# An encoder layer with expert retrieval: 17 gathered accumulations stand in another stage

## The edit

The second front no longer has a visit after each odd unit of its loop (35 rounds, 17 of them odd), and the constant that counts the visits of the second front goes from 89 to 72. GpSimd gathers as many rows fewer before it comes to the second u pass, and the same total before the third tile. The 36 visits between the selections of the second sequence stay as they are in number. The steps of the second u pass from 184 on share out what is left of 256: 131 visits before, 148 after.

```diff
-FRONT_VISITS = 89
+FRONT_VISITS = 72
...
                     c = na_begins(q, n - 1)
                     if c is not None:
                         lo(q, C_RET_QK + c + AHEAD)
-                    visits(q * (n % 2))
```

## What the kernel has to compute

```python
def peer(h, w_q, sub_keys, u, v):
    ...
    def block(args):
        xt, e, g = args
        ue = u[e]
        a = jax.nn.gelu(jnp.einsum('td,tkd->tk', xt, ue))
        ve = v[e]
        return jnp.einsum('tk,tkd->td', g * a, ve)
```

## The kernel as it stood

| | |
|---|---|
| median of 3 runs | 2366.57 us (2355.88 to 2375.58) |
| profiled execution, its own time | 2367.54 us |
| its span in the trace | 2365.7 us |
| matrix products busy (PE) | 2278.4 us, 96% |
| VectorE busy (DVE) | 1774.7 us, 75% |
| GpSimd busy (POOL) | 1263.7 us, 53% |
| ScalarE busy (ACT) | 1047.1 us, 44% |
| moved by DMA | 604.58 MB, mean 256 GB/s |
| first units of the second front's attention | from 666.6 us |

### Its profile

One profiled execution on the slowest core, in us unless ns is written; L12 is line 12 of the kernel. 1 busy time (PEld: TensorE's weight loads), 2 busy tenths in 40 slices (PEclk: granted clock), 3 DMA queues, 4 the chain that ended last, 5 costly groups with the idle time before them and its releaser, 6 DMA issues.

```text
span 2365.7 us, 31440 instructions
## 1 busy us (share of the span) xinstructions
PE 2278.4 (96%) x11117; PEld 1900.2 (80%) x11117; DVE 1774.7 (75%) x3415; ACT 1047.1 (44%) x1783; POOL 1263.7 (53%) x884
## 2 busy tenths in 40 slices
PE   9989999999999889999999899999999999999998
PEld 8779877778876668887888788888888788888886
DVE  7764897364377787579999586685786688888887
ACT  5545444564234324243333375574673333333334
POOL 0002666000442645749887465375575588888860
PEclk9999999999999989999999999999999999999999
DMA  6636767677798665847666588989988999999995
GB/s 223 191 125 196 249 199 241 227 245 247 222 221 197 189 223 196 321 131 218 206 209 198 171 270 293 317 281 310 312 276 320 323 344 357 353 362 351 363 363 181
DMA packets 248780, 604.58 MB, mean 256 GB/s; under 512 B 36384, under 2 KB 102176, under 8 KB 247984
## 3 DMA queue, kind: packets, MB, share of 16 engines
q1 hardware_dynamic: 179616, 396.83, 50.9%
q0 software_dynamic: 67712, 201.61, 25.4%
q10 hardware_dynamic: 1296, 4.13, 0.5%
HBM read 527.22 MB, written 75.24 MB: 255 GB/s over the span
## 4 chain that ended last, share of the span: by engine, by line
PE 47%; DVE 11%; DMA 5%; POOL 2%; issue 1%; ACT 1%; SPq 0%; DVEq 0%; ACTq 0%
PE ps L1428 22%; PE ps L1388 16%; PE ps L1404 3%; PE ps L1110 3%; DMA raw<-in_experts 2%; DVE acc_odd L1990 1%; PE ps L1194 1%; DMA picked<-in_experts,vidx 1%; DVE acc L1990 1%; DMA raw_x<-in_experts 1%; DVE ti L1830 1%; POOL picked L620 1%; DVE ti L1841 1%; DVE one L1895 1%; DVE chosen L1921 1%
## 5 line engine op out<-in xcount | busy, mean ns | idle before, releaser
L620 POOL DMA_INDIRECT picked<-in_experts,vidx x384 | 480.8, 1252 | 605.8 <-issue 296.0
L625 POOL DMA_INDIRECT a_got<-acts,aidx x384 | 494.9, 1289 | 118.3 <-issue 109.2
L1388 PE MATMUL ps<-ht_hi,sp_hi 128*128 128x512 f32 x704 | 281.4, 400 | 0.0
L936 ACT ACTIVATE v_hi<-v_raw 128x1024 fp32r<-128x1024 f32 x128 | 135.8, 1061 | 320.6 <-PE ps L1428 313.5
L1388 PE MATMUL ps<-ht_lo,sp_hi 128*128 128x512 f32 x704 | 275.3, 391 | 0.0
L1990 DVE SCALAR_TENSOR_TENSOR acc<-picked,wts,acc 128x1024 f32<-128x1024 f32 x192 | 252.0, 1313 | 23.3 <-DMA picked<-in_experts,vidx 23.0
L1990 DVE SCALAR_TENSOR_TENSOR acc_odd<-picked,wts,acc_odd 128x1024 f32<-128x1024 f32 x189 | 255.5, 1352 | 15.9 <-DMA picked<-in_experts,vidx 15.8
L890 ACT ACTIVATE act_g<-ps 128x512 f32<-128x512 f32 x128 | 76.5, 598 | 352.2 <-PE ps L1388 352.2
L616 POOL TENSOR_TENSOR sp_lo<-raw,sp_hi 128x1024 fp32r<-128x1024 f32 x62 | 173.2, 2807 | 80.8 <-ACT sp_hi L882 80.3
L1482 DVE TENSOR_TENSOR sp_lo<-raw,sp_hi 128x1024 fp32r<-128x1024 f32 x104 | 126.1, 1223 | 120.4 <-ACT sp_hi L682 104.0
L2041 DVE TENSOR_TENSOR sp_lo<-raw,sp_hi 128x1024 fp32r<-128x1024 f32 x86 | 116.0, 1361 | 132.6 <-ACT sp_hi L882 132.1
(11 more groups left out here) (245 smaller groups left out, 5024.1 us busy)
## 6 DMA issues: line engine op xcount, KB each, us to landing
raw<-in_experts SPq DMA_DIRECT2D x216, 512.0 KB, 5.1
v_raw<-in_experts SPq DMA_DIRECT2D x128, 512.0 KB, 6.1
raw<-in_front SPq DMA_DIRECT2D x104, 512.0 KB, 4.4
acts<-act_g SPq DMA_DIRECT2D x192, 256.0 KB, 4.6
act_in<-acts SPq DMA_DIRECT2D x128, 192.0 KB, 6.1
raw_x<-in_experts SPq DMA_DIRECT2D x40, 512.0 KB
gates<-stage SPq DMA_DIRECT2D x16, 1024.0 KB, 9.2
g_in<-gates SPq DMA_DIRECT2D x128, 128.0 KB, 6.2
```

The costliest lines, as they stand in the source:

```text
L620: pool.indirect_dma_start(picked[n % SLOTS][:, :], None, v_rows, bass.IndirectOffsetOnAxis(ap=vidx[:, n // P, n % P:n % P + 1], axis=0)).t ...
L625: pool.indirect_dma_start(a_got[:, n // P, n % P:n % P + 1], None, acts[n // P // 2], bass.IndirectOffsetOnAxis(ap=aidx[:, n // P, n % P:n ...
L936: act.activation(v_hi[r % 3][:, :], v_raw[r % RING][:, :], ACT.Copy).then_inc(S["v_hi"], 1)
L1388: last = pe.matmul(ps[:, step % 2, :], part[:, k * P:(k + 1) * P], x[:, k, :], start=e == 0, stop=e == 3 * KD - 1, skip_group_check=True)
```

## Forecast, written ahead of the run

The prediction took the matrix engine as the bound in the attention and in the second u pass, where it is 100% busy in three stretches. 2366.6 - 6 + 3 = 2363.6 us; predicted 2363 us, 2350 to 2377 with 8 chances in 10.

## Measured

The kernel now needs 1.3% more time.

The changed kernel takes 2392.65 us (2389.42 to 2401.38) against 2365.76 us for the kernel before in the same comparison: ratio 1.0128, 95% interval 1.0095 to 1.0161. It is slower, and the time lies above the forecast range. The profiled execution of the changed kernel has a span of 2389.9 us.

The account below looks back on a forecast made before the run.

Parts of the forecast that it names:

- a gain of 6 us in the attention: Attention: 17 visits removed save VectorE 22 us, of which 6 us of the matrix engine's 9.1 us wait was taken as gained.
- a cost of 3 us in the second u pass: Second u pass, steps after the 56th: 17 added visits gain nothing and make operands late, put at 3 us.
- The matrix engine bounds the attention: Attention: the matrix engine sets the time, so only savings that reach its 9.1 us wait can shorten the kernel.
- The 9.1 us of waiting: Attention: the matrix engine's wait for copied attention weights, taken as the limit of the gain; part of it would stay.
- The later stages start earlier by what is gained: Stages behind the attention: their work is the same, so they start earlier by as much as the attention gains, 6 us.
- VectorE goes from 87% to 93% in the gate windows and fits: Gate windows, second u pass: some 14 more visits, 18 us in about 340 us, lift VectorE from 87% to about 93%.
- GpSimd is full in one of three stretches read: Second u pass, third stretch: 36 GpSimd instructions with their gaps make 50.1 of 50 us.
- the five slots for gathered rows: Second u pass: slots that fill while gates are stored carry most of the excess, leaving 3 us of late operands.
- The way named as strongest for a slower kernel: Gate windows: full GpSimd and row gathers delay visits and one-hot tiles, 22 us exposed, about 2383 us; slower by over 1%: 0.08.
- Its second half, the bytes of the rows: Gate windows: the gathers' 17 x 0.5 MB, on DMA engines 80 to 85% busy, help hold visits back.

## Afterwards

### Why the prediction was wrong

The prediction was 2363 us, made of a gain of 6 us in the attention and a cost of 3 us in the second u pass. The kernel took 2392.65 us against 2365.76, ratio 1.0128. The main cause: a visit (VectorE adds one gathered row) needs two gathers of GpSimd, and in the gate windows of the second u pass, where VectorE also makes the one-hot tiles of the gates, GpSimd can't issue them as fast as 2.62 visits a step ask for. VectorE then waits for the missing rows in program order (72.1 us, 4.4 before), hands over the one-hot tiles late, and the matrix engine loses 52 us in this pass, more than the attention gives back. 34 us of the 52 are its waits; the other 18 us are the same products at a lower clock, since around the end of waits of 3.2 to 4.8 us the granted clock fell from 2.4 to 1.2 GHz, for 34.1 us in all (none before). With the activation gathers of one tile left out, so one gather a visit, and the same visits in the same places, the loss was gone, the waits and the low clock with it, and the kernel took 2346.75 us, 0.9932 of before.

Not all of the 52 us lie in the rate of the windows. 35.3 us were lost inside the second and third windows. 9.0 us were lost in their first steps, behind the gate stores, where loads of `u` landed late, and 7.8 us in the last steps of the pass, where such a load was issued late behind waiting visits and then took 11.6 us. These two parts were gone both with rows of half the bytes and with one gather a visit.

- The matrix engine bounds the attention, and taking 17 visits out shortens it. Right in mechanism, too small in size: 6 us were taken, the attention gave 12.9 us and the stretch behind it 6.3, of which 2.0 and 2.5 us also appeared in a kernel with the attention of before. The 9.1 us of waiting that stood at the matmuls were read as the ceiling, and part of them was expected to stay. The weight loads' wait for the same copies was 15.7 us, and it vanished whole. Why none of it stayed was not tested.
- A further 6.6 us at the end of the selections were luck. A small multiplication of VectorE took 4.52 us before, where it began 0.35 us behind the start of GpSimd's subtractions, and 0.29 us after, where it began 0.84 us ahead of them. With the activation gathers left out it took 4.51 us again, and the 6.6 us were not gained.
- The later stages start earlier by what is gained. Right: the lead held at 22 to 24 us through 400 us of selections.
- VectorE goes from 87% to 93% in the gate windows and fits. Right as to room: with the activation gathers left out it was busy 80.35 of 87 us, 92%, and the matrix engine had no gap.
- GpSimd is full in one of three stretches read, yet the five slots for gathered rows, which fill during the gate stores, carry most of the excess, so that late operands cost 3 us in all. This is the step that failed. The durations had been read, but no balance was struck for a step: 2.62 visits in the 7.25 us of a window step leave 2.77 us for each, and the means then at hand, 1.17 + 1.20 + 0.60 = 2.97 us, were over it already. Over 16 steps that lacks 8 us, which the slots might carry, and in the first window, where a visit cost 3.0 us, nothing was lost. In the second window the gathers took 1.40 us on average (1.22 before), so a visit cost 3.4 us. Then 16 steps lack 2.62 x 16 x 0.63 = 26 us of GpSimd's time, more than five slots can hold ready, and 29.4 us were lost there, 14.9 in the third, their first steps included. Why they grew so much isn't settled: VectorE was busy 72% of this window, less than the 87% before, and in the second window of a kernel with the changed attention but the old rate of visits in the windows they took 1.43 and 1.35 us too.
- The clock of the matrix engine stood in no term of the sum. 18 us of the loss came through it.
- The way named as strongest for a slower kernel was this one, in its first half: GpSimd full, visits held back, one-hot tiles late. Its size, 22 us of visits appearing in front of the matrix engine, was wrong, since the delay isn't the visits' own time but the lack of rows. Its second half, the bytes of the rows, was at work behind the stores and at the end of the pass, some 17 us, but not inside the windows: with rows of half the bytes the kernel still took 2384.43 us, 1.0098 of its before, at a DMA share of 0.53.

That the rate and not only the number of visits counts was shown from the other side: the kernel before, with its attention untouched and its own 131 visits shared out at the changed kernel's rate in the windows, took 2402.13 us, 1.016 of before. The obvious mending, to keep the old rate in the windows and put the rest between them, gave 2375.85 us (1.0048): the only other free steps are mostly those in which gates are stored, and there the loads of `u` landed in 11.3 to 12.4 us instead of 10.8 to 11.1, which cost 19 us behind the stores. So the 17 visits had been standing in a place that cost 15 to 19 us (12.9 and 6.3 less what the kernel with the old attention had of them), and each place tried for them costs more.

A gather that GpSimd issued took 0.94 us when VectorE ran no instruction with two input tensors beside it, and up to 2.6 us beside visits and one-hot products. With visits of half the columns the gathers' mean fell from 1.33 to 1.17 us and the kernel took 2362.33 us (0.9998). The Trainium skill, page "SBUF — State Buffer", section "SBUF: two separate sides", says that VectorE and GpSimd share a pair of ports under an exclusive lock, held for a whole instruction, and that a VectorE instruction with two SBUF inputs takes it only against a GpSimd instruction that reads SBUF. A visit has two such inputs, and a gather reads its indices from SBUF. The trace agrees in kind: a gather under two visits took 2.60 us, and VectorE's multiplication beside GpSimd's two subtractions took 4.52 us instead of 0.29. Whether it is this lock that holds a gather up, no run here shows by itself.

### What to carry to other kernels

Work moved into a stage "with room" must be checked against each engine's time for one period of that stage, the one that feeds the moved work included: here 2.77 us were left for a visit, and GpSimd needed 3.4. Take the durations from the densest part of the stage, not from the whole, and leave room for them to grow: here they went from 1.22 to 1.40 us once the feeding engine had no slack. And a visit that waits in program order delays all that stands behind it, so its price is the lateness of its data, not its own duration. Where the matrix engine then waits, the wait is not the whole price: 34 us of waits brought 18 us of slower products with them.

### What the runs showed of the hardware

- GpSimd's gathers of 128 rows cost the same by their number, not by their bytes: 1328 ns for rows of 4 KB and 1339 ns for rows of 2 KB in the same pass, and 1330 to 1400 ns for rows of 4 bytes. The Trainium skill, page "Perfetto Trace Analysis", section "DMA Instruction — SWDGE (GPSIMD)", says that the reported interval ends when the descriptors are generated, not when the data has moved; the trace agrees, since the interval stayed while the landing changed (median 6.0 to 4.8 us).
- From 1390 to 1850 us of the changed kernel, the 41 gathers beside which VectorE ran no instruction with two input tensors took 0.935 to 0.948 us. The other 190 took 1.41 us on average, the 86 of them with more than 0.6 us of a visit beside them 1.65 us. It need not be a visit: 32 gathers with no visit beside them, but more than 0.6 us of a one-hot or low-part product, took 1.30 us.
- It goes the other way too: VectorE's multiplication of 128 x 128 took 4.52 us when it began 0.35 us behind GpSimd's first of two subtractions (4.71 us for both), and 0.29 us when it began ahead of them.
- Each of the eight pieces at 1.2 GHz in the changed kernel's pass, 34.1 us in all, began within 1 us of the end of a wait of the matrix engine of 3.2 to 4.8 us. The same 2491 products took 18.0 us longer.
- A small wait at the matmuls can stand for a larger loss: 9.1 us there, 15.7 us at the weight loads, 12.9 us regained, of which 2.0 us can be a difference between executions.
